# Two late-scaled feed-forward blocks: ACT's loop over up slots written out, and both middle tiles of the last pair ahead of split and modulation

## The chip, the cores and the metric

One core of one Trainium2 chip. The metric is the device time of one execution in microseconds; lower is better.

## The reference, cut to what matters

Two layers of a first block (attention and retention, then a feed-forward), then a second block with context tokens and modulation by a condition vector. The part around the change is the first block's feed-forward:

```python
hf = rms_norm(h_res, ffn_norm_g[l])
gate, up = jnp.split(hf @ w_gate_up[l], 2, axis=-1)
h_res = h_res + (jax.nn.silu(gate) * up) @ w_down[l]
...
mx = jnp.split((s_c @ ada_w[i] + ada_b[i])[:, None, :], N_MOD, axis=-1)
```

The model width is 1024, the hidden width 2816 (22 tiles of 128). There are 272 tokens in layer 0 and 256 in layer 1, and the last line is computed on the side, row by row, while the feed-forwards run.

## The kernel before

**Slots.** Weights come in slots of up to sixteen 128x128 tiles, two buffers b = 0 and 1. SP loads a slot into `raw[b]`, ACT rounds it to `w_hi[b]`, DVE subtracts to get `w_lo[b]` (both are called split in the code), TensorE multiplies three times for each tile: hi by hi, hi by lo, lo by hi (`gemm`, L841 to L843). `raw[b]` may be loaded again once `w_lo[b]` is written; `w_hi[b]` may be written again once TensorE has finished with the slot. Every engine has its own stream of instructions in fixed order, and semaphores join them: `slot_done`, `hi_ready`, `lo_ready`, `evac_done`, `mid_h`, `mid_ready` and others.

**A feed-forward** (`ffn`) has two halves. The first has 12 up slots (a gate tile and an up tile each, six pairs) and then 8 down slots of 12 tiles; the second has 10 up slots and 8 down slots of 10 tiles. An up slot gives one middle tile `mid_hi`, `mid_lo`; a down slot needs all the middle tiles of its half, and TensorE waits for the last two where it comes to them. The matmul of a slot takes its result to the banks `gp[b]`, which DVE must empty (`evac_done`) before slot b is used again.

**Late scaling.** In the feed-forwards f = 0 and f = 1 (layers 0 and 1) the norm's factor is applied behind the matmul. For each up slot DVE does `hidden_scaled` (L2133: `sg` = gate x `ssum`; L2136: `midf` = up x `ssum`), ACT the Silu of `sg` (L1556), DVE `hidden_product` (L2141: `midf` x `sg`), ACT `round_hidden` (L1563: `mid_hi`), DVE `hidden_lo` (L2149: `mid_lo`). DVE's `scaled_slot` strings them together, in this order: `hidden_scaled`, `hidden_lo` of the slot before, `split` of the slot after next (L1951), `hidden_product`. ACT's order for each slot is split (L1461), Silu, `round_hidden`; it runs in a loop of pairs (`act.Fori`), and the last pair stands behind the loop. The other feed-forwards (f = 2 to 5) take the branch `late is None` on ACT and `scaled_by is None` on DVE.

**Modulation.** Between its slots DVE does `ada` (L2103, L2105, L2108): two products with sums over a 128x1024 tile of `ada_w`, which GpSimd's queue loads. In f = 0 and f = 1 there is one for each pair, behind b = 0, in all phases but the last.

**The context norm.** In the second half of f = 1 (`ni == CTX_NORM`) the norm of the context tokens for the next stage is prepared among the slots: `derive` (L2570, L2572), `scaled_half` (L2031: `tn`), ACT's `norm2_half` (L1497: `xn_hi`), DVE's `lo_half` (L2040: `xn_lo`). Behind the last pair DVE clears the sum (L1956), adds the down slot's result to the residual `R` (L2279) and goes on with a tile of the context norm and the split.

Of the kernel before, what the change touches and what calls it, by code (L numbers as in the profile page):

```python
# [52 lines left out]
SIDE_T = 16  # L53
# [91 lines left out]
def build(nc, dram, out):  # L145
    ctx = ExitStack()
    with ctx:
# [182 lines left out]
        CTX_NORM = 4  # L330
# [1124 lines left out]
        def _(act):  # L1455
            A = nc.scalar.activation

            def split(p, b, tiles):
                act.wait_ge(raw_in[b], p * 16 + 16)
                act.wait_ge(slot_done, free_at(2 * p + b))  # L1460
                A(w_hi[b][:, 0:tiles, :], raw[b][:, 0:tiles, :], ACT.Copy).then_inc(hi_ready, 1)  # L1461
# [28 lines left out]
            def norm2_half(ni, l, which, c, ks):  # L1490
                for k in ks:
                    if c == 0:
                        act.wait_ge(t_ready, tiled(ni) + k + 1)
                    else:
                        act.wait_ge(tc_ready, ctx_tiles(ni) + k + 1)
                    a = slice(c * SEQ, (c + 1) * SEQ)
                    A(xn_hi[:, k, a], tn[:, k % 2, a], ACT.Identity, bias=mods[:, l * MOD_T + 3 * which * KT + k, c:c + 1])\  # L1497
                        .then_inc(xch_ready if c else xh_ready, 1)
# [45 lines left out]
            def ffn(p0, n, nxt, ni, late=None):  # L1544

                for half, (up, cnt) in enumerate(((FF_A // 2, FF_A), (FF_B // 2, FF_B))):
                    j0 = (late or 0) * FF_T + (0 if half == 0 else FF_A)

                    def silu(p, j, b):

                        if late is None:
                            act.wait_ge(slot_done, done_at(2 * p + b))
                            A(sg[:, b, 0:n], gp[b][0][:, 0:n], ACT.Silu).then_inc(sg_ready, 1)  # L1553
                        else:
                            act.wait_ge(gate_scaled, j0 + j + 1)
                            A(sg[:, b, 0:n], sg[:, b, 0:n], ACT.Silu).then_inc(sg_ready, 1)  # L1556

                    def round_hidden(p, j, b):
                        if late is None:
                            act.wait_ge(evac_done, done_at(2 * p + b))  # L1560
                        else:
                            act.wait_ge(mid_f, j0 + j + 1)
                        A(mid_hi[:, j, 0:n], midf[:, b, 0:n], ACT.Copy).then_inc(mid_h, 1)  # L1563
                    with act.Fori(0, up - 1) as i:
                        for b in range(2):
                            if late is None:
                                silu(p0 + i, i * 2 + b, b)
                            split(p0 + i + 1, b, SIDE_T)
                            if late is not None:
                                silu(p0 + i, i * 2 + b, b)  # L1570
                            round_hidden(p0 + i, i * 2 + b, b)
                    for b in range(2):
                        if late is None:
                            silu(p0 + up - 1, 2 * up - 2 + b, b)
                        split(p0 + up, b, cnt)
                        if late is not None:
                            silu(p0 + up - 1, 2 * up - 2 + b, b)
                        round_hidden(p0 + up - 1, 2 * up - 2 + b, b)
                        if half == 1 and ni == CTX_NORM:
                            norm2_half(ni, *HALF_MOD[ni], 1, (b,))  # L1580
                    p0 = p0 + up
                    if half == 1 and ni == CTX_NORM:
                        for i in range(KT // 2 - 1):
# [10 lines left out]
                    p0 = p0 + KT // 2  # L1594
# [346 lines left out]
        def _(dve):  # L1941
# [169 lines left out]
            def ffn(p0, f, n, residual, nxt, ni, gate=None, late=(), scaled_by=None):  # L2111
# [15 lines left out]
                for half, (up, cnt) in enumerate(((FF_A // 2, FF_A), (FF_B // 2, FF_B))):  # L2127
# [19 lines left out]
                    def hidden_lo(j, b):  # L2147
                        dve.wait_ge(mid_h, j0 + j + 1)
                        V.tensor_tensor(mid_lo[:, j, 0:n], midf[:, b, 0:n], mid_hi[:, j, 0:n].bitcast(F32),  # L2149
                                        ALU.subtract).then_inc(mid_ready, 1)  # L2150

                    def scaled_slot(i, b, tiles, first=False):

                        hidden_scaled(p0 + i, i * 2 + b, b)
                        if not first:
                            hidden_lo(i * 2 + b - 1, 1 - b)
                        split(p0 + i + 1, b, tiles)
                        hidden_product(p0 + i, i * 2 + b, b)
# [14 lines left out]
                    for b in range(2):  # L2173
                        if scaled_by is None:
                            hidden(p0 + up - 1, 2 * up - 2 + b, b)
                            split(p0 + up, b, cnt)
                            hidden_lo(2 * up - 2 + b, b)
                        else:
                            scaled_slot(up - 1, b, cnt)
                            if b == 1:  # L2180
                                hidden_lo(2 * up - 1, 1)
                        if half == 1 and ni == CTX_NORM:
                            if b == 0:
                                dve.wait_ge(cs_row, 1)
                                derive(0, 0)
                            scaled_half(ni, 1, b)
                            lo_half(ni, 1, b)
                        modulation(2 * half, up - 1, b)
                    p0 = p0 + up
                    if half == 1:  # L2190
                        clear_sum(ni)
# [676 lines left out]
```

## Time and profile before

| | |
|---|---|
| median of 3 runs | 2304.03 us (2303.01 to 2305.49) |
| profiled execution, its time | 2302.83 us |
| profiled execution, its span | 2301.2 us, mean granted clock 0.994 |
| TensorE busy | 2258.3 us (98%) |
| DVE busy | 1462.8 us (64%) |
| ACT busy | 847.0 us (37%) |
| HBM | 149 GB/s over the span |

Times in the rows count from the first instruction of the span. A row of a timeline is: start, duration, engine, line, operation, output <- inputs with shapes, the number of instructions, and in brackets the idle time ahead of it with what ended it. Matmul rows overlap: a matmul of 256 columns starts about 0.12 us after the one before it, though its row shows 0.28.

### The profile page before, as it was taken

The numbers are of one execution on the slowest core, as the hardware profiler recorded it, in microseconds if no ns is written. First come the engines' busy times: TensorE is split into PE (matmuls) and PEld (weight loads), VectorE is DVE, ScalarE is ACT, GpSimd is POOL, SyncE is SP. The second block draws the span as 40 slices with busy tenths as digits, with TensorE's granted clock in tenths as the row PEclk, the third lists the DMA queues.
The fourth block names the chain that finished last, engine by engine and source line by source line (L and its number), as shares of the span: only waits on it lengthen the run. The fifth ranks groups of instructions, "written<-read, shape, count | busy, mean of one in ns | idle before, by whom it ended". The sixth has DMA issues, their size and how long they took to land.

```text
span 2301.2 us, 37388 instructions
## 1 busy us (share of the span) xinstructions
PE 2258.3 (98%) x14172; PEld 2033.1 (88%) x14172; DVE 1462.8 (64%) x2310; ACT 847.0 (37%) x1130; POOL 160.2 (7%) x235
## 2 busy tenths in 40 slices
PE   8999999999999999999999999999999999999998
PEld 8999999999999988888888888888888888879998
DVE  4547777556778787678778767773333346556555
ACT  4445444435634432222432222232212234445443
POOL 0110000130000110001001101000000001000000
PEclk9999999999999999999999999999999999999999
DMA  6225665323665565455335545433233223123553
GB/s 230 98 74 195 206 239 174 124 83 103 210 237 187 180 207 183 164 192 177 106 130 204 182 162 199 160 115 110 77 105 109 71 95 127 56 74 128 173 192 128
DMA packets 65483, 343.21 MB, mean 149 GB/s; under 512 B 7152, under 2 KB 10480, under 8 KB 42608
## 3 DMA queue, kind: packets, MB, share of 16 engines
q1 hardware_dynamic: 44656, 266.47, 33.3%
q0 software_dynamic: 20736, 75.51, 9.8%
q8 instruction: 59, 0.97, 0.2%
q14 instruction: 32, 0.26, 0.0%
HBM read 340.90 MB, written 1.05 MB: 149 GB/s over the span
## 4 chain that ended last, share of the span: by engine, by line
PE 79%; issue 11%; DVE 6%; ACT 3%; DMA 1%; POOL 0%; DVEq 0%; SPq 0%; ACTq 0%; POOLq 0%
PE gpt L841 20%; PE gpt L843 19%; PE gpt L842 19%; DVE w_lo L1951 2%; ACT w_hi L1461 2%; PE gpt L938 1%; PE gpt L766 1%; PE gpt L939 1%; PE gpt L940 1%; PE gpt L767 1%; PE gpt L768 1%; PE mbt L1121 1%; PE gpt L1336 1%; PE gpt L1337 1%; PE gpt L1338 1%
## 5 line engine op out<-in xcount | busy, mean ns | idle before, releaser
L841 PE MATMUL gpt<-xn_hi,w_hi 128*128 128x512 f32 (+2 forms) x2256 | 747.3, 331 | 5.7 <-DVE w_lo L1951 5.7
L842 PE MATMUL gpt<-xn_lo,w_hi 128*128 128x512 f32 (+2 forms) x2256 | 742.8, 329 | 0.0
L843 PE MATMUL gpt<-xn_hi,w_lo 128*128 128x512 f32 (+2 forms) x2256 | 742.7, 329 | 0.0
L1951 DVE TENSOR_TENSOR w_lo<-raw,w_hi 128x2048 fp32r<-128x2048 f32 (+2 forms) x280 | 567.6, 2027 | 249.7 <-ACT w_hi L1461 249.5
L1461 ACT ACTIVATE w_hi<-raw 128x2048 fp32r<-128x2048 f32 (+2 forms) x280 | 476.4, 1702 | 390.9 <-PE gpt L843 356.5
L841 PEld LDWEIGHTS gpt<-xn_hi,w_hi 128*128 128x128 f32 x2256 | 426.5, 189 | 46.6 <-issue 7.1
L842 PEld LDWEIGHTS gpt<-xn_lo,w_hi 128*128 128x128 f32 x2256 | 426.6, 189 | 37.6
L843 PEld LDWEIGHTS gpt<-xn_hi,w_lo 128*128 128x128 f32 x2256 | 426.5, 189 | 37.5
L841 PE MATMUL gpt<-mid_hi,w_hi 128*128 128x512 f32 (+2 forms) x996 | 333.1, 334 | 4.7 <-DVE mid_lo L2149 4.5
L842 PE MATMUL gpt<-mid_lo,w_hi 128*128 128x512 f32 (+2 forms) x996 | 332.2, 334 | 0.0
L843 PE MATMUL gpt<-mid_hi,w_lo 128*128 128x512 f32 (+2 forms) x996 | 332.2, 334 | 0.0
L1553 ACT ACTIVATE sg<-gpt 128x512 f32<-128x512 f32 (+1 forms) x88 | 47.9, 544 | 548.9 <-PE gpt L843 531.4
L841 PEld LDWEIGHTS gpt<-mid_hi,w_hi 128*128 128x128 f32 x996 | 188.4, 189 | 24.4 <-DVE mid_lo L2149 5.7
L842 PEld LDWEIGHTS gpt<-mid_lo,w_hi 128*128 128x128 f32 x996 | 188.5, 189 | 18.3
L843 PEld LDWEIGHTS gpt<-mid_hi,w_lo 128*128 128x128 f32 x996 | 188.5, 189 | 18.2
L2145 DVE TENSOR_TENSOR midf<-sg,gpt 128x512 f32<-128x512 f32 (+1 forms) x88 | 54.7, 621 | 213.1 <-ACT sg L1553 212.5
L2103 DVE CUSTOM_DVE_ANT_0 sqb<-ada_w,cond 128x1024 f32<-128x1024 f32 x144 | 175.7, 1220 | 4.6
L2105 DVE CUSTOM_DVE_ANT_0 ada_w<-ada_w,cond 128x1024 f32<-128x1024 f32 x144 | 175.7, 1220 | 0.0
L555 POOL DMA_DIRECT2D ada_w<-in_ada x144 | 76.6, 532 | 903.4 <-DVE mods L2108 898.3
L2290 DVE SCALAR_TENSOR_TENSOR R<-gpt,gcol,R 128x256 f32 (+1 forms) x100 | 44.4, 479 | 115.5 <-PE gpt L843 114.3
L1563 ACT ACTIVATE mid_hi<-midf 128x512 f32 (+5 forms) x132 | 68.5, 519 | 117.1 <-DVE midf L2141 104.3
L2149 DVE TENSOR_TENSOR mid_lo<-midf,mid_hi 128x512 f32 (+5 forms) x132 | 73.0, 553 | 2.2 <-ACT mid_hi L1563 2.0
(341 smaller groups left out, 2734.5 us busy)
## 6 DMA issues: line engine op xcount, KB each, us to landing
raw<-in_up_a SPq DMA_DIRECT2D x72, 1024.0 KB, 4.7
ada_w<-in_ada POOLq DMA_DIRECT2D x144, 512.0 KB, 3.5
raw<-in_up_b SPq DMA_DIRECT2D x60, 1024.0 KB, 4.8
raw<-in_down_a SPq DMA_DIRECT2D x48, 768.0 KB, 4.3
raw<-in_down_b SPq DMA_DIRECT2D x48, 640.0 KB, 3.9
raw<-in_win SPq DMA_DIRECT2D x16, 1024.0 KB, 4.8
raw<-in_qkv SPq DMA_DIRECT2D x12, 1024.0 KB, 4.8
raw<-in_wout SPq DMA_DIRECT2D x8, 1024.0 KB, 4.8
```

Source lines behind the costliest of these rows:

```text
L555: nc.gpsimd.dma_start(ada_w[r % 2][:, :], dram["ada"][it + i * n + r]).then_inc(ada_in[r % 2], 16)
L841: mm(o, w_hi[b][:, j, :], hi(k), start=(k == 0), stop=False)
L842: mm(o, w_hi[b][:, j, :], lo(k), start=False, stop=False)
L843: last = mm(o, w_lo[b][:, j, :], hi(k), start=False, stop=(k == kt - 1))
L1461: A(w_hi[b][:, 0:tiles, :], raw[b][:, 0:tiles, :], ACT.Copy).then_inc(hi_ready, 1)
L1553: A(sg[:, b, 0:n], gp[b][0][:, 0:n], ACT.Silu).then_inc(sg_ready, 1)
L1563: A(mid_hi[:, j, 0:n], midf[:, b, 0:n], ACT.Copy).then_inc(mid_h, 1)
L1951: V.tensor_tensor(w_lo[b][:, 0:tiles, :], raw[b][:, 0:tiles, :], w_hi[b][:, 0:tiles, :].bitcast(F32), ALU.subtract).then_inc(lo_ready, 1)
L2103: V.tensor_tensor_reduce(sqb[:, 2:4, :].rearrange("p a n -> p (a n)"), ada_w[b][:, :], cond[:, 0, :], 1.0, 0.0, ALU.mult, ALU.add, macc[:, ...
L2105: V.tensor_tensor_reduce(ada_w[b][:, :], ada_w[b][:, :], cond[:, 1, :], 1.0, 0.0, ALU.mult, ALU.add, macc[:, b, 1:2]).then_inc(ada_sum, 1)
L2145: V.tensor_tensor(midf[:, b, 0:n], sg[:, b, 0:n], gp[b][1][:, 0:n], ALU.mult).then_inc(evac_done, 1)
L2149: V.tensor_tensor(mid_lo[:, j, 0:n], midf[:, b, 0:n], mid_hi[:, j, 0:n].bitcast(F32), ALU.subtract).then_inc(mid_ready, 1)
```

## The change

ACT: for the late feed-forwards the loop over the pairs is replaced by the same instructions written out. In the last pair, ACT's order becomes split b = 0, Silu, `round_hidden`, Silu, `round_hidden`, split b = 1, and then both tiles of the context norm. DVE: in the last pair the second slot's `hidden_scaled`, the two `hidden_lo` and its product come ahead of `split` of b = 1, and the context norm's tiles and the modulation of the pair come behind both.

```diff
-                    with act.Fori(0, up - 1) as i:
-                        for b in range(2):
-                            if late is None:
+                    if late is None:
+                        with act.Fori(0, up - 1) as i:
+                            for b in range(2):
                                 silu(p0 + i, i * 2 + b, b)
-                            split(p0 + i + 1, b, SIDE_T)
-                            if late is not None:
+                                split(p0 + i + 1, b, SIDE_T)
+                                round_hidden(p0 + i, i * 2 + b, b)
+                    else:
+                        for i in range(up - 1):
+                            for b in range(2):
+                                split(p0 + i + 1, b, SIDE_T)
                                 silu(p0 + i, i * 2 + b, b)
-                            round_hidden(p0 + i, i * 2 + b, b)
+                                round_hidden(p0 + i, i * 2 + b, b)
                     for b in range(2):
+                        if late is not None and b == 0:
+                            split(p0 + up, b, cnt)
+                        silu(p0 + up - 1, 2 * up - 2 + b, b)
                         if late is None:
-                            silu(p0 + up - 1, 2 * up - 2 + b, b)
-                        split(p0 + up, b, cnt)
-                        if late is not None:
-                            silu(p0 + up - 1, 2 * up - 2 + b, b)
+                            split(p0 + up, b, cnt)
                         round_hidden(p0 + up - 1, 2 * up - 2 + b, b)
-                        if half == 1 and ni == CTX_NORM:
-                            norm2_half(ni, *HALF_MOD[ni], 1, (b,))
+                        if late is not None and b == 1:
+                            split(p0 + up, b, cnt)
+                    if half == 1 and ni == CTX_NORM:
+                        norm2_half(ni, *HALF_MOD[ni], 1, (0, 1))
...
                             hidden_lo(2 * up - 2 + b, b)
-                        else:
-                            scaled_slot(up - 1, b, cnt)
-                            if b == 1:
-                                hidden_lo(2 * up - 1, 1)
-                        if half == 1 and ni == CTX_NORM:
-                            if b == 0:
-                                dve.wait_ge(cs_row, 1)
-                                derive(0, 0)
-                            scaled_half(ni, 1, b)
-                            lo_half(ni, 1, b)
-                        modulation(2 * half, up - 1, b)
+                            modulation(2 * half, up - 1, b)
+                    if scaled_by is not None:
+                        scaled_slot(up - 1, 0, cnt)
+                        hidden_scaled(p0 + up - 1, 2 * up - 1, 1)
+                        hidden_lo(2 * up - 2, 0)
+                        hidden_product(p0 + up - 1, 2 * up - 1, 1)
+                        hidden_lo(2 * up - 1, 1)
+                        split(p0 + up, 1, cnt)
+                        for b in range(2):
+                            if half == 1 and ni == CTX_NORM:
+                                if b == 0:
+                                    dve.wait_ge(cs_row, 1)
+                                    derive(0, 0)
+                                scaled_half(ni, 1, b)
+                                lo_half(ni, 1, b)
+                            modulation(2 * half, up - 1, b)
```

## Rows read from the trace of the kernel before

**Rows 1.** Timeline of ACT, first half of f = 1, one pass of its loop

```profile
580.43 1.28 ACT L1461 ACT_TABLE_LOAD   x1
...
581.73 1.91 ACT L1461 ACTIVATE w_hi<-raw 128x2048 fp32r<-128x2048 f32 x1
...
583.66 1.28 ACT L1556 ACT_TABLE_LOAD   x1
```

**Rows 2.** Timeline of TensorE, first half of f = 1, starts of two slots

```profile
586.10 0.38 PE L841 MATMUL gpt<-xn_hi,w_hi 128*128 128x256 f32 x1 [0.44 <-DVE w_lo L1951]
...
598.76 0.38 PE L841 MATMUL gpt<-xn_hi,w_hi 128*128 128x256 f32 x1 [0.44 <-DVE w_lo L1951]
```

**Rows 3.** Timeline of ACT, second half of f = 1, two splits a pair apart

```profile
701.55 1.91 ACT L1461 ACTIVATE w_hi<-raw 128x2048 fp32r<-128x2048 f32 x1 [0.17 <-PE gpt L843]
...
713.07 1.91 ACT L1461 ACTIVATE w_hi<-raw 128x2048 fp32r<-128x2048 f32 x1 [0.17 <-PE gpt L843]
```

**Rows 4.** Timeline of TensorE, first down slot of the four halves

```profile
262.44 0.28 PE L841 MATMUL gpt<-mid_hi,w_hi 128*128 128x272 f32 x1
...
267.32 0.39 PE L841 MATMUL gpt<-mid_hi,w_hi 128*128 128x272 f32 x1 [0.59 <-DVE mid_lo L2149]
...
364.17 0.39 PE L841 MATMUL gpt<-mid_hi,w_hi 128*128 128x272 f32 x1 [0.86 <-DVE mid_lo L2149]
...
640.99 0.38 PE L841 MATMUL gpt<-mid_hi,w_hi 128*128 128x256 f32 x1 [0.75 <-DVE mid_lo L2149]
...
735.71 0.39 PE L841 MATMUL gpt<-mid_hi,w_hi 128*128 128x256 f32 x1 [2.02 <-DVE mid_lo L2149]
```

**Rows 5.** Timeline of ACT, end of the up slots of f = 0, both halves

```profile
262.70 1.49 ACT L1461 ACTIVATE w_hi<-raw 128x1536 fp32r<-128x1536 f32 x1 [1.92 <-PE gpt L843]
...
266.37 0.43 ACT L1563 ACTIVATE mid_hi<-midf 128x272 fp32r<-128x272 f32 x1 [1.86 <-DVE midf L2141]
...
360.02 1.28 ACT L1461 ACTIVATE w_hi<-raw 128x1280 fp32r<-128x1280 f32 x1 [2.39 <-PE gpt L843]
```

**Rows 6.** Timeline of DVE, end of the up slots of f = 0, first half

```profile
262.72 0.43 DVE L2133 TENSOR_TENSOR sg<-gpt,ssum 128x272 f32<-128x272 f32 x1
263.07 0.43 DVE L2136 TENSOR_TENSOR midf<-gpt,ssum 128x272 f32<-128x272 f32 x1
...
264.22 1.76 DVE L1951 TENSOR_TENSOR w_lo<-raw,w_hi 128x1536 fp32r<-128x1536 f32 x1 [0.38 <-ACT w_hi L1461]
...
265.90 0.43 DVE L2141 TENSOR_TENSOR midf<-midf,sg 128x272 f32<-128x272 f32 x1
...
266.83 0.44 DVE L2149 TENSOR_TENSOR mid_lo<-midf,mid_hi 128x272 fp32r<-128x272 f32 x1 [0.50 <-ACT mid_hi L1563]
```

**Rows 7.** Timeline of DVE, end of the up slots of f = 1, second half

```profile
727.70 0.17 DVE L2570 SCALAR_TENSOR_TENSOR amul<-mods,vec 128x16 f32<-128x16 f32 x1
...
727.99 0.48 DVE L2031 SCALAR_TENSOR_TENSOR tn<-R,amul,mbt 128x256 f32<-128x256 f32 x1
...
729.05 0.48 DVE L2040 SCALAR_TENSOR_TENSOR xn_lo<-tn,mods,xn_hi 128x256 fp32r<-128x256 f32 x1 [0.58 <-ACT xn_hi L1497]
...
729.45 1.22 DVE L2103 CUSTOM_DVE_ANT_0 sqb<-ada_w,cond 128x1024 f32<-128x1024 f32 x1
...
731.93 0.41 DVE L2133 TENSOR_TENSOR sg<-gpt,ssum 128x256 f32<-128x256 f32 x1
...
736.62 0.48 DVE L2040 SCALAR_TENSOR_TENSOR xn_lo<-tn,mods,xn_hi 128x256 fp32r<-128x256 f32 x1 [0.58 <-ACT xn_hi L1497]
...
737.11 0.27 DVE L1956 MEMSET ssum<- 128x256 f32 x1
...
737.96 1.48 DVE L1951 TENSOR_TENSOR w_lo<-raw,w_hi 128x1280 fp32r<-128x1280 f32 x1
```

**Rows 8.** Busy time by stretch (columns in the first row)

```profile
core 0: us, PE busy (x) PEld busy (x) DVE busy (x) ACT busy (x) POOL busy (x), PEclk, DMA share, GB/s
489.60:496.30 6.70, 6.70 (x33) 6.47 (x33) 1.49 (x3) 4.40 (x9) 4.24 (x5) 0.50 0.30 94
731.90:735.30 3.40, 1.78 (x14) 1.49 (x12) 2.92 (x7) 0.83 (x2) 0.00 (x0) 1.00 0.00 0
```

**Rows 9.** DMA issues of the page: KB each, us to landing

```profile
raw<-in_down_a SPq DMA_DIRECT2D x48, 768.0 KB, 4.3
```

## Prediction

> **What bounds the kernel now.** I read the page first: TensorE is busy nearly throughout (the table above), so only a place where it stands still can give time. Next the table of waits of TensorE. The change touches the two feed-forward blocks with late scaling (f = 0 with 272 columns, f = 1 with 256), so I looked for its waits there. It waits for `w_lo` again and again in one loop, the first half of f = 1, and for `mid_lo` once at each of the four passages from up slots to down slots. Then I read ACT's and DVE's timelines at those five places, in order of time.
>
> In the first half of f = 1, every pass of ACT's loop holds two table loads of 1.28 us, one ahead of `w_hi` of b = 0 and one ahead of the Silu [rows 1]. The loops of f = 0 and of the second half of f = 1 hold none. `w_hi` starts 1.30 us late for it, `w_lo` follows it, and the next slot waits: a pair of slots takes 598.76 - 586.10 = 12.66 us [rows 2]. In the second half of f = 1, with the same work and no loads, a pair takes 713.07 - 701.55 = 11.52 us [rows 3], 5.76 a slot or 0.120 a matmul; there TensorE never waits inside the loop. At a passage the first down slot wants `mid_lo` of its last tile, late in all four cases [rows 4].
>
> **The change, part by part.**
>
> *ACT written out.* Order and operations stay, so what can go is the loop's own work and what the loop forces. The loads stand in a loop that is entered with another table set than its end leaves; where entry and end agree (f = 0) there are none. Written out, every Silu after the first finds its set. The Trainium skill (ScalarE activation tables: per-element evaluation and per-set limits, section Table sets in the compiler and the runtime) says that the loads are placed block by block; by that rule they go too.
>
> Worth: from 586.10 on there are eight slots, four pairs, each 12.66 - 11.52 = 1.14 too long [rows 2, 3]: 4.56, I take 4.6. I checked that the stall doesn't return from DVE: with `w_hi` at 580.43, `w_lo` runs from 582.4 to 584.7, and its slot is wanted half a pair's excess ahead of 586.10, at 585.5. After that DVE's order is that of the second half, which has room. The table load of the first Silu stays, hidden ahead of DVE's first scaled tile. The waits for the first pair are DVE's and stay. Elsewhere loop work lies in ACT's idle time: 0. Bounds: 0 if the loads stay, 4.6. **-4.6 us.**
>
> *The last pair, f = 0, first half.* Before: when slot 11 ends (262.7), ACT rounds the weights (`w_hi`), DVE scales two tiles, makes a lo, splits, and only then multiplies at 265.90 and starts `mid_lo` at 266.83 [rows 5, 6]. TensorE waits until 267.32 for it [rows 4] and comes to down slot 1 at 267.8.
> After: DVE needs three operations of 0.35 each (262.72 to 263.07), so the product starts at 263.77; ACT's `mid_hi` follows 0.47 later (265.90 to 266.37), at 264.24; `mid_lo` 0.93 after the product and done at 265.1, wanted at 266.6. That wait goes. But ACT's `w_hi` for down slot 1 now starts as `mid_hi` ends, at 264.6, `w_lo` 1.52 later (262.70 to 264.22) at 266.1, and ends at 267.86. Down slot 0 ends at 262.44 [rows 4] + 36 x 0.125 = 266.95, so TensorE waits for `w_lo`, and with 0.25 us to notice and restart slot 1 runs from 268.1. That is +0.3: the wait has changed hands.
> Next late: the modulation of b = 0 (ada, 2.48 us of DVE [rows 7]), which used to lie ahead of the last slot's end, now lies behind this `w_lo`, at 267.8 to 270.3. Behind it in DVE's queue wait residual 0 and the split of down slot 2, which ends at 272.55; it was wanted at 272.6: +0.15. The loop's own ada comes next and the split of slot 3 ends at 277.4 against 277.3: +0.3. From slot 4 on DVE has caught up. Sum **+0.7**.
>
> *f = 0, second half.* Ten tiles: down slot 0 lasts 30 x 0.125 = 3.77. Counted from the end of the last up slot (360.0 [rows 5]), `w_hi` starts at 1.9, `w_lo` 1.3 later, lasts 1.5 and frees slot 1 at 4.9, where it began at 4.65, two matmuls and a restart behind 364.17 [rows 4]: +0.2. Then ada, the clearing and residual 0 put the split of down slot 2 at 7.7 to 9.2 while slot 1 ends at 8.6: +0.8. Sum **+1.0**.
>
> *f = 1, first half.* As the first, in steps of 0.120: slot 1 +0.25, slot 2 +0.3, slot 3, again behind an ada, +0.5. Sum **+1.1**.
>
> *f = 1, second half.* Here DVE also prepares the context norm. The last up slot ends at 730.4, but DVE comes only at 731.93, after derive, tn, xn_lo and ada [rows 7], and TensorE waits 2.02 for `mid_lo` until 735.71 [rows 4]; down slot 1 starts four matmuls on, with the slow restart, at 736.17, slot 2 30 x 0.120 = 3.6 later, 739.77.
> After: DVE comes at 730.4, the product at 731.4, `mid_lo` is done at 732.8, in time. `w_hi` starts at 732.2, `w_lo` runs from 733.50 to 734.98; slot 1 starts at 735.2, 1.0 earlier, and ends at 738.8. Then DVE has, ahead of the split of down slot 2: derive to tn 0.29, tn to xn_lo 1.06, xn_lo to ada 0.40, ada 2.48, tn to xn_lo again 1.06, to the clearing 0.49, and 0.85 more to `w_lo` (the differences of starts in [rows 7], the 0.49 from 736.62). From 734.9, when DVE is free again, that is 6.63: `w_lo` starts at 741.5, ends at 743.0, and slot 2 runs from 743.25 in place of 739.77. TensorE stands still for 4.3 us. **+3.5**. It isn't given back: the following down slots run at TensorE's own pace.
>
> *Clock.* A pause of 4.3 us is new. The granted clock fell to half in three stretches (6.7 us in [rows 8], one other as long, one twice as long), each after small matmuls; the pause of 2.0 us within 731.9 to 735.3 left it at 1.00 [rows 8]. Bounds for a longer one: 0, as after that pause, and 3.4 (6.7 us at half rate). Ahead of those falls TensorE at least held short matmuls and here it does nothing at all, so I take a fall: if it sets in during the pause, some 4 us of dense matmuls are left at half rate, **+2.0**.
> The Trainium skill (TensorE: Matmul & The Clock Gate, Part 1) says that an idle array is put back to 1.2 GHz and wins 2.4 GHz back only by sustained work; by that rule the fall is sure and the sum is as here, by the 2.0 us pause alone it would be 2.0 lower.
>
> *Loads.* SP's load of the next `raw` waits for `w_lo`. For down slot 3 it starts 1.9 us later; it lands 4.3 us on [rows 9], at 272.2, ACT wants it at 272.9. Cover 0.7 us; a load that lands later than that costs the rest. At the last passage the `raw` of slot 4 is 3.6 later, as are its users: 0. GpSimd's ada loads only shift.
>
> **Sum.** -4.6 + 0.7 + 1.0 + 1.1 + 3.5 = +1.7, with the clock +3.7. On the profiled execution's 2302.83 us that is 2306.5; the median of the runs is 1.2 above that execution, so I predict 2307.7.
>
> **The rivals.**
> 1. *The clock stays up*: 2304.0 + 1.7 = 2305.7. For it: the 2.0 us pause. Against: here the pause is twice as long.
> 2. *The table loads stay* in the written-out part: no -4.6, 2310.3 to 2312.3. For it: only that I don't see the compiler's work; against: f = 0 has none.
> 3. *Faster*: the second wait is not there, as `w_lo` and ada find room, and the four `mid_lo` waits go (0.9, 1.1, 1.0 and 2.3 with restart [rows 4]). -4.6 - 5.3 gives 2294.1. It decides if `w_lo` of down slot 1 is ready before slot 0 ends and the split of slot 2 before slot 1 ends; by the rows it is 0.9 us and at the last passage 4.2 us too late.
> 4. *More late than counted*: `raw` landing late beside ada's loads adds 1 to 3: 2309 to 2311.
>
> **Chances.** Forecast with the fall 0.45 (own range 2305.5 to 2309.5), rival 1 0.25, rival 2 0.08, rival 3 0.10, rival 4 0.12. A measurement of this kernel tells about 0.2% (4.6 us) from no change: 2299.4 and 2308.6. Faster is rival 3 with a little, 0.11; slower is rival 2, nearly all of 4 and a quarter of the forecast, 0.28; within 0.61. The range 2303.5 to 2311.0 leaves out rival 3 and the top of 2.
>
> **What would show it.** A single table load in the first half of f = 1, and slots 5.76 apart there; at the passages TensorE's waits are for `w_lo`, at down slots 1 and 2, the last of them about 4.3 us long, with the clock at half right behind it. The forecast is wrong if table loads stand there in pairs, if DVE is idle where I put ada, or if the wait for down slot 2 of the last passage is under 2 us.

## The result: slower, by more than was forecast

The changed kernel takes 2311.72 us (median of 5 runs; 2310.38 to 2315.16), the kernel before 2304.03 us (now also of 5 runs; 2298.79 to 2305.49). The two medians are 7.7 us apart. The ratio, which is taken over the runs and is not the quotient of the two medians (1.0033), is 1.0044, with a 95% interval of 1.0031 to 1.0058, that is 7 to 13 us. Forecast were 2307.7 us, within 2303.5 to 2311.0, and no measurable change as the likeliest (0.61 against 0.28 for slower): it is slower, and the time lies 0.7 us above the range. The profiled execution took 2310.38 us with a span of 2308.7 us.

The page of the changed kernel, in its section of the costliest groups, has two lines that differ much from before. The last columns are the idle time just before the group and what ended most of it. First the same groups in the kernel before, where TensorE's 4.7 us were mostly for `mid_lo` and no DMA is named for DVE's 4.6 us, then the changed kernel.

```profile
L841 PE MATMUL gpt<-mid_hi,w_hi 128*128 128x512 f32 (+2 forms) x996 | 333.1, 334 | 4.7 <-DVE mid_lo L2149 4.5
...
L2103 DVE CUSTOM_DVE_ANT_0 sqb<-ada_w,cond 128x1024 f32<-128x1024 f32 x144 | 175.7, 1220 | 4.6
```

```profile
L841 PE MATMUL gpt<-mid_hi,w_hi 128*128 128x512 f32 (+2 forms) x996 | 336.3, 338 | 14.0 <-DVE w_lo L1957 13.7
...
L2109 DVE CUSTOM_DVE_ANT_0 sqb<-ada_w,cond 128x1024 f32<-128x1024 f32 x144 | 175.8, 1221 | 9.1 <-DMA ada_w<-in_ada 4.5
```

TensorE waits 14 us at down slots now, and for `w_lo`; and DVE waits for a transfer that was not named there before. TensorE's timeline shows where, one row for each down slot whose first matmul came late (down slots 1, 2, 3; 1, 2; 1, 2, 3; 1, 2 of the four halves). It answers to [rows 4]. 266.79 carries no bracket, but the matmul before it stands 0.28 us ahead, where 0.125 is usual.

```profile
262.03 0.39 PE L841 MATMUL gpt<-mid_hi,w_hi 128*128 128x272 f32 x1 [0.78 <-DVE w_lo L1957]
...
266.79 0.39 PE L841 MATMUL gpt<-mid_hi,w_hi 128*128 128x272 f32 x1
...
273.81 0.39 PE L841 MATMUL gpt<-mid_hi,w_hi 128*128 128x272 f32 x1 [2.25 <-DVE w_lo L1957]
...
363.35 0.40 PE L841 MATMUL gpt<-mid_hi,w_hi 128*128 128x272 f32 x1 [1.05 <-DVE w_lo L1957]
...
367.85 0.39 PE L841 MATMUL gpt<-mid_hi,w_hi 128*128 128x272 f32 x1 [0.47 <-DVE w_lo L1957]
...
636.78 0.38 PE L841 MATMUL gpt<-mid_hi,w_hi 128*128 128x256 f32 x1 [0.90 <-DVE w_lo L1957]
...
641.54 0.38 PE L841 MATMUL gpt<-mid_hi,w_hi 128*128 128x256 f32 x1 [0.19 <-DVE w_lo L1957]
...
648.66 0.38 PE L841 MATMUL gpt<-mid_hi,w_hi 128*128 128x256 f32 x1 [2.55 <-DVE w_lo L1957]
...
734.96 0.38 PE L841 MATMUL gpt<-mid_hi,w_hi 128*128 128x256 f32 x1 [1.37 <-DVE w_lo L1957]
...
742.99 0.58 PE L841 MATMUL gpt<-mid_hi,w_hi 128*128 128x256 f32 x1 [4.18 <-DVE w_lo L1957]
```

The waits for `mid_lo` are gone, all four. Two waits stand out that I hadn't forecast: 2.25 and 2.55 us, each at down slot 3 of a first half. DVE's timeline there (f = 0, first half) shows what DVE waited for; the run two_buf below tests it as the cause.

```profile
261.81 1.22 DVE L2109 CUSTOM_DVE_ANT_0 sqb<-ada_w,cond 128x1024 f32<-128x1024 f32 x1
...
264.22 0.16 DVE L2114 TENSOR_TENSOR mods<-macc,vec 128x2 f32<-128x2 f32 x1
...
264.90 1.75 DVE L1957 TENSOR_TENSOR w_lo<-raw,w_hi 128x1536 fp32r<-128x1536 f32 x1
...
268.76 1.23 DVE L2109 CUSTOM_DVE_ANT_0 sqb<-ada_w,cond 128x1024 f32<-128x1024 f32 x1 [2.10 <-DMA ada_w<-in_ada]
...
271.93 1.75 DVE L1957 TENSOR_TENSOR w_lo<-raw,w_hi 128x1536 fp32r<-128x1536 f32 x1
```

And GpSimd's queue, the load of the next weights of the modulation:

```profile
265.05 0.54 POOL L555 DMA_DIRECT2D ada_w<-in_ada  x1 [18.22 <-DVE mods L2114]
```

In these two blocks the modulation has one buffer, so the next load may start only when the last row product has been taken (`mods`, 264.22). The moved modulation ends late, the load is issued at 265.05, the weights are there at 268.76, and DVE has been ready since 266.65. The split of down slot 3 stands behind it in DVE's queue, ends at 273.68, and TensorE starts at 273.81.

The granted clock answers to [rows 8]. The last column but two is the clock; three of the stretches begin close to one of the three long pauses, the fourth is the place of the old wait for `mid_lo`.

```profile
core 0: us, PE busy (x) PEld busy (x) DVE busy (x) ACT busy (x) POOL busy (x), PEclk, DMA share, GB/s
274.40:277.81 3.41, 3.41 (x18) 3.41 (x17) 3.25 (x4) 0.00 (x0) 0.00 (x0) 0.50 0.85 275
649.90:653.31 3.41, 3.41 (x18) 3.41 (x17) 3.16 (x6) 0.00 (x0) 0.00 (x0) 0.50 0.83 273
742.00:748.83 6.83, 5.84 (x27) 5.85 (x28) 4.44 (x8) 2.06 (x3) 0.00 (x0) 0.50 0.52 184
731.90:735.30 3.40, 2.03 (x18) 1.83 (x17) 2.36 (x5) 1.40 (x2) 0.00 (x0) 1.00 0.01 2
```

**Where the time went.** Matmul by matmul the two kernels do the same on TensorE, so the traces can be laid over each other and the lag read at any matmul. I do this in two stretches: f = 0 from the first matmul of its third up slot to the restart on `xn_hi` behind it (202.11 to 399.45 before, 196.25 to 399.29 after), and f = 1 likewise to the first matmul of f = 2 (573.64 to 762.79 before, 573.45 to 768.80 after). f = 0 takes 5.70 us longer and f = 1 6.20 us, 11.90 in all. The rest of the span is 4.4 us shorter (1914.7 and 1910.3 us). The clock also falls at places that the change doesn't touch: leaving out the last microseconds of the span, it fell there for 27.3 us in the profiled execution before and for 20.5 after. These 6.8 us less at half clock can be worth 3.4 us at most; the remaining 1 us is not explained.

### The profile page after: what moved, and what is told of

Its sections match the earlier page's. It is cut to its first block, busy times and chain, and to the rows that moved or that the text cites. A ratio compares the mean times of both kernels' runs of the same rounds, so it can differ in the third digit from the quotient of the medians.

```text
span 2308.7 us, 37249 instructions
## 1 busy us (share of the span) xinstructions
PE 2259.5 (98%) x14172; PEld 2035.4 (88%) x14172; DVE 1463.1 (63%) x2310; ACT 834.8 (36%) x1121; POOL 161.0 (7%) x235
## 4 chain that ended last, share of the span: by engine, by line
PE 81%; issue 10%; DVE 5%; ACT 3%; DMA 1%; POOL 0%; SPq 0%; DVEq 0%; POOLq 0%; ACTq 0%
PE gpt L841 21%; PE gpt L842 20%; PE gpt L843 20%; DVE w_lo L1957 2%; ACT w_hi L1461 1%; PE gpt L938 1%; PE gpt L766 1%; PE gpt L767 1%; PE gpt L768 1%; PE gpt L939 1%; PE gpt L940 1%; PE mbt L1121 1%; PE gpt L1336 1%; PE gpt L1338 1%; PE gpt L1337 1%
## 5 line engine op out<-in xcount | busy, mean ns | idle before, releaser
L1563 ACT ACTIVATE mid_hi<-midf 128x512 f32 (+4 forms) x132 | 68.5, 519 | 114.5 <-DVE midf L2147 101.6
```

## The experiments

Each run's profile was read in the same two stretches. These sums tell more than the medians, as the rest of the span moves by some us from one execution to the next. Each comes from a single profiled execution, but act_only and halves were profiled twice, and their sums came back within 0.1 us (the two parts within 0.6). One fall of the clock behind a long wait adds 1.5 us or more. The medians of the kernel before were 2304.65 us beside act_only, order_only, ada_back and two_buf, 2302.18 beside halves, silu_first, keep_clock and last_old, and 2303.47 beside the last two; its stretches are those of the one profile. The first four expectations below speak of one stretch, from 202.11 to 762.79 us (560.7 before, 572.5 in the changed kernel). It holds the 174.2 us between the two stretches, which moved with the clock in the runs (178.1 in act_only), so I compare what each expects against before with the last column: -4.6 was expected for act_only and -4.47 came, +16.4 and +14.26 for order_only, -2.8 and -1.25 for ada_back, +3.8 and +1.72 for two_buf.

| kernel | median us (runs) | ratio to before | f = 0 | f = 1 | sum | against before |
|---|---|---|---|---|---|---|
| before | 2304.03 (5) | | 197.34 | 189.15 | 386.49 | |
| changed | 2311.72 (5) | 1.0044 [1.0031, 1.0058] | 203.04 | 195.35 | 398.39 | +11.90 |
| act_only | 2298.23 (11) | 0.9967 [0.9954, 0.9981] | 197.50 | 184.52 | 382.02 | -4.47 |
| order_only | 2316.47 (6) | 1.0052 [1.0032, 1.0072] | 202.97 | 197.78 | 400.75 | +14.26 |
| ada_back | 2300.98 (12) | 0.9981 [0.9969, 0.9994] | 199.18 | 186.06 | 385.24 | -1.25 |
| two_buf | 2303.36 (12) | 1.0005 [0.999, 1.0021] | 198.50 | 189.71 | 388.21 | +1.72 |
| silu_first | 2299.78 (12) | 0.9984 [0.9973, 0.9996] | 197.38 | 185.81 | 383.19 | -3.30 |
| keep_clock | 2307.93 (12) | 1.0023 [1.001, 1.0036] | 201.21 | 191.67 | 392.88 | +6.39 |
| last_old | 2304.14 (12) | 1.0008 [0.9997, 1.002] | 203.75 | 187.84 | 391.59 | +5.10 |
| halves | 2294.98 (12) | 0.9975 [0.996, 0.999] | 196.16 | 183.26 | 379.42 | -7.07 |
| act_only_b | 2297.72 (12) | 0.9978 [0.9963, 0.9993] | 197.81 | 184.31 | 382.12 | -4.37 |
| halves_b | 2295.02 (12) | 0.9968 [0.9953, 0.9983] | 196.67 | 182.69 | 379.36 | -7.13 |

### One part alone: act_only and order_only

act_only is the kernel before with ACT's loop written out for the late blocks, nothing else. order_only is the changed kernel with that loop put back.

```diff
-                    with act.Fori(0, up - 1) as i:
-                        for b in range(2):
-                            if late is None:
+                    if late is None:
+                        with act.Fori(0, up - 1) as i:
+                            for b in range(2):
                                 silu(p0 + i, i * 2 + b, b)
...
+                    else:
+                        for i in range(up - 1):
+                            for b in range(2):
+                                split(p0 + i + 1, b, SIDE_T)
                                 silu(p0 + i, i * 2 + b, b)
-                            round_hidden(p0 + i, i * 2 + b, b)
+                                round_hidden(p0 + i, i * 2 + b, b)
```

> ACT's loop written out, the last pair left in the order of before. My theory, that the table loads in the first half of f = 1 are all that this half of the change gives: the stretch from TensorE's wait in the second up slot of f = 0 (202.11 before, 196.25 after the change) to its wait ahead of the first slot of f = 2 (762.79 and 768.80) takes 560.7 - 4.6 = 556.1 us, slots in that half 5.76 apart, no ACT table load in the loop but one. Ratio about 0.998. The rival, that written-out code costs ACT something elsewhere (fetching, or a changed phase of its waits): 560.7 or more.

> The new order in the last pair alone, ACT's loop kept with its table loads. Theory: the whole loss comes from the order, so the same stretch takes 572.5 + 4.6 = 577.1 us, 16.4 over before; TensorE's wait for down slot 3 in the first halves of f = 0 and f = 1 is again 2.2 to 2.6 us. Ratio about 1.006. Rival, that the two parts work on each other (without the written-out loop DVE arrives with more room): under 574.

act_only is faster: 2298.23 us. Its f = 1 takes 184.52 instead of 189.15 us, and the lag against the kernel before falls from 0 to -4.54 us within the first half of f = 1, in steps of 1.14 us a pair. Its timeline of TensorE keeps the waits of [rows 4] as they were:

```profile
641.51 0.39 PE L841 MATMUL gpt<-mid_hi,w_hi 128*128 128x256 f32 x1 [0.72 <-DVE mid_lo L2153]
...
735.96 0.39 PE L841 MATMUL gpt<-mid_hi,w_hi 128*128 128x256 f32 x1 [2.03 <-DVE mid_lo L2153]
```

order_only is the slowest of all, 14.26 us in the two stretches; its f = 0 shows what the changed kernel shows (202.97 and 203.04). The two parts alone sum to 9.8 us and not to the 11.9 of the whole, and order_only stayed 2.1 us under what was expected, because in its execution the clock fell less: not at all behind the wait of 2.29 us in the first half of f = 1, and for 3.4 us and not 6.8 at the last passage. So the two parts of the change work against each other, and the whole loss is the order's.

### Why the loop was slow: silu_first

The forecast put the 4.6 us on table loads that the loop is forced to make. silu_first keeps the loop and puts a Silu of one column ahead of the second feed-forward. The first one has a Silu just ahead of it already, that of the condition vector, and its loop had no loads. In the kernel before:

```profile
191.20 1.28 ACT L1753 ACT_TABLE_LOAD   x1
192.50 1.91 ACT L1753 ACTIVATE cond<-cond 128x2048 f32<-128x2048 f32 x1
```

The edit:

```diff
                     A(cond[:, :, :], cond[:, :, :], ACT.Silu).then_inc(cond_ready, 1)
+                else:
+                    A(lams[:, 6:7], lams[:, 6:7], ACT.Silu).then_inc(cond_ready, 1)
                 ffn(pl + S_FFN1 // 2, OUT_TOK[L][1], [SIDE_T, SIDE_T], 2 * L + 2, L)
```

> The kernel before with its ScalarE loop kept and one Silu of a single column ahead of the second feed-forward, so that the loop is entered with Silu's table in place. If the 4.6 us of the written-out form are the two table loads of 1.28 us in each pass, the loads vanish from the loop, and the stretch of f = 1 falls from 189.15 to about 184.5 us, as in act_only. The rival is that the loop itself costs the time (its branch and its register work), or that the loads stay in its body whatever comes before it: then the stretch stays at about 189 us.

ACT's timeline has one load, ahead of that Silu, and none in the loop that follows:

```profile
559.81 1.28 ACT L1755 ACT_TABLE_LOAD   x1
561.11 0.20 ACT L1755 ACTIVATE lams<-lams 128x1 f32<-128x1 f32 x1
```

At the end of the up slots of the first half its lag is -4.54 us, as in act_only. The loop costs nothing by itself; what costs is to enter it with another table set than its body leaves. By the Trainium skill (ScalarE activation tables: per-element evaluation and per-set limits, section Table sets in the compiler and the runtime) the loads are placed block by block; both runs agree, with the loads gone from the loop (ten in the first half of f = 1 before, one after). f = 1 ends at 185.81 and not at 184.5, because here the clock fell behind the wait for `mid_lo`, and that cost 1.48 us (the lag went from -4.80 to -3.32):

```profile
core 0: us, PE busy (x) PEld busy (x) DVE busy (x) ACT busy (x) POOL busy (x), PEclk, DMA share, GB/s
728.80:732.21 3.41, 3.41 (x18) 3.41 (x18) 3.34 (x7) 1.76 (x3) 0.00 (x0) 0.51 0.24 101
```

### The wait for the modulation's weights: ada_back and two_buf

ada_back is the changed kernel with the modulation of the last pair in its old place, between b = 0 and b = 1. two_buf leaves it in the new place and loads the weights alternately into both buffers in f = 0 and 1 (DVE's loops over slots are written out there, since the buffer now changes from turn to turn).

```diff
                         scaled_slot(up - 1, 0, cnt)
+                        modulation(2 * half, up - 1, 0)
                         hidden_scaled(p0 + up - 1, 2 * up - 1, 1)
...
                                 lo_half(ni, 1, b)
-                            modulation(2 * half, up - 1, b)
```

```diff
                     if n == 0:
                         continue
+                    if n == 1:
+                        for t in range(it, it + PAIRS[ph]):
+                            pool.wait_ge(ada_used, t + 1)
+                            nc.gpsimd.dma_start(ada_w[t % 2][:, :], dram["ada"][t]).then_inc(ada_in[t % 2], 16)
+                        continue
...
-                        ada(it + i, 0, turns[0] + i)
+                        ada(it + i, (it + i) % 2, (it + i) // 2)
```

> The changed kernel with the modulation of the last pair back in its old place, behind the product of b = 0 and ahead of the last up slot's scaling. Theory (the moved modulation is the loss): the waits for down slots 2 and 3 go in the first three passages, the exchange of mid_lo for w_lo at slot 1 stays (+0.25 each), the pause at down slot 2 of the last passage falls from 4.2 to about 1.8 us, no fall of the clock at a passage. Stretch 560.7 - 4.6 + 0.8 + 1.0 = 557.9 us. Rival (the order of mid tiles and split is the loss by itself): above 562.

> The changed kernel with the modulation left late, but its weights loaded into both buffers by turns in f = 0 and f = 1, so that a load may start one modulation earlier (DVE's loops over these slots are written out for it). Theory (the wait at down slot 3 comes from the ada load that can only start behind the moved modulation, and lands 3.6 us later): DVE's idle time ahead of ada for a DMA goes from 2.1 and 2.4 us to 0, TensorE's wait for down slot 3 of the two first halves from 2.2 and 2.6 us to 0.2 to 0.5, and the clock doesn't fall there; the pause of 4.2 at the last passage stays. Stretch 572.5 - 8.0 = 564.5. Rival (the raw load of slot 3, which lands late, or DVE's own work is what is late): the two waits stay over 1.5 us and the stretch at 570 to 573.

In two_buf each load is issued one modulation earlier, into the other buffer, and DVE goes from `w_lo` straight to the next modulation (row of DVE; the bracket of 268.76 above is gone):

```profile
265.75 1.75 DVE L1965 TENSOR_TENSOR w_lo<-raw,w_hi 128x1536 fp32r<-128x1536 f32 x1
267.42 1.22 DVE L2117 CUSTOM_DVE_ANT_0 sqb<-ada_w,cond 128x1024 f32<-128x1024 f32 x1
```

The waits at down slot 3 are gone, which answers the rival too (they would have stayed over 1.5 us if the `raw` load or DVE's own work were late), and with them the two falls of the clock behind them: the lag stays at 0.20 us from down slot 3 of f = 0 on, where it was 2.85 and then 4.47. Everything else of the new order is still there, among it the last passage:

```profile
735.94 0.38 PE L849 MATMUL gpt<-mid_hi,w_hi 128*128 128x256 f32 x1 [4.18 <-DVE w_lo L1965]
```

The sum is +1.72 us, the ratio 1.0005. ada_back loses the same waits another way, and at the last passage, where the modulation of 2.5 us is no longer in the queue, its pause is 1.70 us instead of 4.18 and no clock falls; its sum is -1.25. Its rival, a stretch above 562 (+1.3), didn't come, but it is still 3.2 us behind act_only. Laid over act_only's trace, its lag grows by 0.3, 0.2 and 0.5 us where waits for `w_lo` at down slot 1 (0.85, 1.01, 1.21 us) stand in place of those for `mid_lo`, in the first three passages. At the last passage slot 1 gives back 0.9 (a wait of 1.14) and the pause at slot 2 costs 1.95, so that 1.1 are lost. Another 0.65 us creep in over the up slots of the second half of f = 0, where no row shows a wait, and the rest in small steps at later down slots; what makes these stays open. So about 2 of the 3.2 us are the order of middle tiles and split by itself.

### The clock: keep_clock

keep_clock is the changed kernel with matmuls whose result nobody reads, where TensorE would stand still.

```diff
+                    first = 0
+                    if f < DEPTH and (half == 0 or f == 1):
+                        first = 2
+                        for s in range(4):
+                            if s == (3 if half == 0 else 2):
+                                keep_clock(4 if half == 0 else 8, mb[0])
+                            gemm(p0 + s // 2, s % 2, cnt, 1, mh, ml, n, mid_ready, f * FF_T + (0 if half == 0 else FF_A))
```

> The changed kernel with matmuls added whose result is never used: four ahead of down slot 3 in the first halves of f = 0 and 1, eight ahead of down slot 2 in the last passage, where TensorE otherwise stands still for the low weights. My theory says that of the changed kernel's 11.9 us in the two stretches the half clock after the three pauses holds 1.7 + 1.7 + 3 us: with the matmuls the clock stays up, the low weights come when they came before, and the stretches take about 398.4 - 6 = 392 us. The rival is that the fall isn't bound to these pauses, or that the added matmuls (about 0.3 us each) cost what they save: 397 to 400 us.

The trace lists each added one as two matmuls. Its timeline ahead of down slot 3 of f = 0 and down slot 2 of the last passage:

```profile
272.56 2.00 PE L692 MATMUL mbt<-tab 128*128 128x272 f32 x8
274.89 0.36 PE L841 MATMUL gpt<-mid_hi,w_hi 128*128 128x272 f32 x1 [0.33 <-issue]
...
735.37 3.83 PE L692 MATMUL mbt<-tab 128*128 128x272 f32 x16
739.74 0.36 PE L841 MATMUL gpt<-mid_hi,w_hi 128*128 128x256 f32 x1 [0.55 <-issue]
```

And the clock over what follows the last passage's pause, to be read beside 0.50 in the changed kernel:

```profile
core 0: us, PE busy (x) PEld busy (x) DVE busy (x) ACT busy (x) POOL busy (x), PEclk, DMA share, GB/s
740.00:746.83 6.83, 6.83 (x59) 6.83 (x59) 5.90 (x11) 2.88 (x5) 0.00 (x0) 1.00 0.59 192
```

Measured from the start of their stretch, the slots behind the added matmuls start within 0.3 us of where they did at slot 3, and 0.6 later at the last passage, once the half clock before it is taken off. So the waiting is still there, and the clock stays at 1.00 in both blocks. 392.88 us against 398.39 is 5.5 us less; the half clock in the changed kernel cost 1.62 + 1.57 + 2.66 = 5.85 by its lags. So the falls hung on the pauses, and their price is as read. What is left over before, 6.4 us, is waiting, after the 4.5 us that the table loads gave.

### The last passage alone: last_old

last_old is the changed kernel with the old order in the second half of f = 1 alone.

```diff
-                        if late is not None and b == 0:
+                        if late is not None and (b == 0 or (half == 1 and ni == CTX_NORM)):
                             split(p0 + up, b, cnt)
...
-                    if scaled_by is not None:
+                    if scaled_by is not None and half == 1 and ni == CTX_NORM:
+                        for b in range(2):
+                            scaled_slot(up - 1, b, cnt)
...
+                    elif scaled_by is not None:
```

> The changed kernel with its new order in the first three passages, and the old order in the last (second half of f = 1). My theory puts 4.2 us of pause for the low weights, in place of 2.0 for the middle tile, and the half clock behind it (about 3 us), on the new order of that passage alone: the stretch of f = 1 falls from 195.35 to about 189 us, and that of f = 0 stays at 203. The rival is that the late load of the modulation's weights in the first half reaches the last passage too, so that the stretch of f = 1 falls by less than 4 us.

f = 1 falls to 187.84 us, 7.5 less than in the changed kernel. f = 0 stays slow, at 203.75; the 0.7 us over the changed kernel's 203.04 are nearly all a fall of the clock at its end (403.2 to 406.6), at small matmuls. The first-half wait is there, the last passage has its 2.0 us for `mid_lo` back, and neither was followed by half clock (granted 1.00 from 656.7 to 660.1 and behind 742.56):

```profile
656.70 0.38 PE L841 MATMUL gpt<-mid_hi,w_hi 128*128 128x256 f32 x1 [2.25 <-DVE w_lo L1957]
...
742.56 0.39 PE L841 MATMUL gpt<-mid_hi,w_hi 128*128 128x256 f32 x1 [2.02 <-DVE mid_lo L2155]
```

About 6 of the 7.5 us are the last passage (its terms below sum to 6.35); the rest, 1.2 us, fits the clock that didn't fall in the first half. The new order there is a loss by itself.

### A version that beats both: halves, and act_only_b beside halves_b

The new order's aim, no wait for `mid_lo`, can be had without moving the modulation and without a late split. halves is act_only with `w_hi` and `w_lo` of the last pair's second slot made in two halves, and the last `mid_lo` between the halves of `w_lo`.

```diff
+                            A(w_hi[1][:, 0:c, :], raw[1][:, 0:c, :], ACT.Copy).then_inc(part_hi, 1)
+                            silu(p0 + up - 1, 2 * up - 1, 1)
+                            A(w_hi[1][:, c:cnt, :], raw[1][:, c:cnt, :], ACT.Copy).then_inc(hi_ready, 1)
...
+                            hidden_scaled(p0 + up - 1, 2 * up - 1, 1)
+                            hidden_lo(2 * up - 2, 0)
+                            hidden_product(p0 + up - 1, 2 * up - 1, 1)
+                            part_lo(part_hi, 2 * f + half + 1, 0, cnt // 2)
+                            hidden_lo(2 * up - 1, 1)
+                            part_lo(hi_ready, 2 * (p0 + up) + 2, cnt // 2, cnt).then_inc(lo_ready, 1)
```

> ScalarE's part written out as in act_only, the modulation in its old place, and only in the last pair the cast of the hidden weights and the subtraction for their low half cut into two halves, so that the second middle tile is made between the two halves of the subtraction. My theory is that what TensorE waits for is the time from the wait for the cast to the last of three tiles on VectorE, and that this order brings the middle tiles earlier without bringing the subtraction's end much later. Then the waits for the middle tile of act_only in the first three passages (0.87, 1.14 and 1.00) go, that of the last passage falls from 2.31 to about 1.0, and the two stretches together take about 382.0 - 4.3 = 377.7 us; ratio to before about 0.995. The rival is that a cut instruction costs its fixed part twice, so that the low weights end 0.3 to 0.6 later in every passage and the wait only changes its name: the stretches then take 381 to 384 us and the ratio is that of act_only, 0.997.

The sequence on DVE at the last passage, and TensorE's waits there:

```profile
721.16 0.42 DVE L2154 TENSOR_TENSOR midf<-midf,sg 128x256 f32<-128x256 f32 x1
721.50 0.82 DVE L2196 TENSOR_TENSOR w_lo<-raw,w_hi 128x640 fp32r<-128x640 f32 x1
722.24 0.42 DVE L2162 TENSOR_TENSOR mid_lo<-midf,mid_hi 128x256 fp32r<-128x256 f32 x1
722.57 0.82 DVE L2196 TENSOR_TENSOR w_lo<-raw,w_hi 128x640 fp32r<-128x640 f32 x1
```

```profile
722.71 0.39 PE L842 MATMUL gpt<-mid_hi,w_hi 128*128 128x256 f32 x1 [0.79 <-DVE mid_lo L2162]
...
723.52 0.38 PE L842 MATMUL gpt<-mid_hi,w_hi 128*128 128x256 f32 x1 [0.19 <-DVE w_lo L2196]
```

DVE has no gap between the four. The two halves of 640 columns take 1.81 us to the next start (721.50 to 723.31), where the one `w_lo` of the changed kernel takes 1.41 (733.33 to 734.74, shown below). Between them the second `mid_lo` has its 0.33, so the cut itself costs 0.07. The waits for `mid_lo` of the first three passages are gone, that of the last is down from 2.03 to 0.79, and short ones for `w_lo` take part of the gain back (0.43 at 365.69, 0.24 at 647.33, 0.19 above). The sum is 379.42: 2.6 us less than act_only, not the 4.3 that I expected, and not the rival's nothing.

Whether 2.6 us are more than the scatter was asked again, both kernels in one comparison.

> The kernel act_only again, to stand in the same comparison as halves_b. Its two stretches take 382.0 us, so against halves (379.4) it should be about 2.6 us slower, if the time outside the two stretches is the same in the mean. Rival: chance falls of the clock elsewhere cover so small a difference, and the two medians lie within 1.5 us of each other in either order.

> The kernel halves again, beside act_only_b. If its 2.6 us in the two stretches (379.4 against 382.0) are a gain of the whole kernel, its median lies 1.5 to 4 us below that of act_only_b, at a ratio to before of about 0.996; stretches 379.4. Rival: the medians lie within 1.5 us of each other.

2297.72 and 2295.02: 2.7 us apart, at sums of 382.12 and 379.36. The intervals of the two ratios overlap, so the times alone don't settle it; the sums, twice the same, do. By the medians halves is faster than the kernel before by 8.5 us in that comparison (ratio 0.9968, so 0.3%) and by 7.2 in its first, with 1 outside both intervals. It was never timed beside the changed kernel, but their sums are 19 us apart.

## Why the prediction was wrong

The terms of its sum, beside the lag between the two traces at the same matmuls (what each adds to it):

| term | forecast | measured |
|---|---|---|
| table loads, first half of f = 1 | -4.6 | -4.54 |
| f = 0, first half: slot 1, slot 2 | +0.3, +0.15 | +0.09, +0.25 |
| f = 0, first half: slot 3 | +0.3 | +2.51 |
| half clock behind it | 0 | +1.62 |
| f = 0, second half: slot 1, slot 2 | +0.2, +0.8 | +0.08, +0.74 |
| f = 1, first half: slot 1, slot 2 | +0.25, +0.3 | +0.05, +0.45 |
| f = 1, first half: slot 3 | +0.5 | +2.80 |
| half clock behind it | 0 | +1.57 |
| f = 1, second half: slot 1, slot 2 | -1.0, +4.5 | -0.75, +4.44 |
| half clock behind it | +2.0 | +2.66 |
| all else in the two stretches | 0 | -0.07 |
| sum | +3.7 | +11.9 |

- **Table loads**: right, in mechanism and size, and shown by two runs with different edits (act_only, silu_first).
- **The exchange of waits** at down slots 1 and 2: right. All eight terms are within 0.25 us.
- **The last passage**: right, the clock apart. The order of operations on DVE was the one forecast: `w_lo` of slot 2 was put 6.63 us behind the one of slot 1 and stands 6.63 behind (741.37 - 734.74), and the pause was put at 4.3 and is 4.18.

```profile
732.17 0.42 DVE L2155 TENSOR_TENSOR mid_lo<-midf,mid_hi 128x256 fp32r<-128x256 f32 x1 [0.48 <-ACT mid_hi L1563]
733.33 1.49 DVE L1957 TENSOR_TENSOR w_lo<-raw,w_hi 128x1280 fp32r<-128x1280 f32 x1 [0.73 <-ACT w_hi L1461]
734.74 0.17 DVE L2581 SCALAR_TENSOR_TENSOR amul<-mods,vec 128x16 f32<-128x16 f32 x1
...
741.37 1.48 DVE L1957 TENSOR_TENSOR w_lo<-raw,w_hi 128x1280 fp32r<-128x1280 f32 x1
```

- **Clock**: a fall at the last passage was forecast at 2.0 and cost 2.66, as the half clock held for 5.8 us behind the restart (742.99 to 748.83). Behind the same pause it held for 3.4 us in order_only and in two_buf and cost 1.6 and 1.5, so that the fall was foreseen, but how near 2.0 came is luck. By the Trainium skill (TensorE: Matmul & The Clock Gate, Part 1) the idle array is put back to 1.2 GHz; the three pauses of 4.18 us (changed, order_only, two_buf) all brought 0.50, which agrees: in the changed kernel it set in during the pause, in the other two 0.5 and 1.1 us behind the restart.
- **The step that failed** is the last sentence of *Loads*: "GpSimd's ada loads only shift." It put the wait for them at nothing, and so the two terms of slot 3 at +0.3 and +0.5 with no fall of the clock behind them. They came to +2.51 and +2.80, and to +1.62 and +1.57 for the clock. The shift was the fault. The load of the next weights can start only when the moved modulation ends, and DVE comes to the next modulation 2.45 us after that (264.22 to 266.65), while a load needs 4.5 (264.22 to 268.76). In the kernel before, DVE's timeline has 8.6 us between the same two points (262.64 to 271.20), so that the load was never seen to matter. I reckoned with the place of the moved instruction in DVE's queue and with the `raw` loads behind it, but not with the load that it releases. The two slots 3 make 4.5 of the 8.2 us that were missing, and the half clock behind them 3.2. two_buf shows the cause (the load let go one modulation earlier, both waits gone), and keep_clock the clock's share.
- **Rival 4** named "`raw` landing late beside ada's loads" and 1 to 3 us. The landing that was late was ada's own, it was late because it was released late and not for company on the wires (3.7 us from its issue at 265.05, beside a median of 3.5 for all these loads on both pages), and it cost 7.7 us with its clock. The `raw` of down slot 3, which the forecast gave 0.7 us of cover, came in time: ACT's `w_hi` of that slot (266.83) waited for TensorE and not for a load. ACT did wait 3.47 us for the `raw` of slot 4 (until 271.79), which the late `w_lo` of slot 2 had released, but this reached nobody, as DVE came to that slot's split only at 273.94, straight from other work.
- **Range**: the sum of the stretches would have put the median at 2304.0 + 11.9 = 2315.9, far above the range; it is 2311.7. The time outside the two blocks, 4.4 us shorter in the profiled execution, is of that size, but 11.9 lies within the interval of 7 to 13 us too, so that 5 runs on either side don't tell a shorter rest from chance. That the median came within 0.7 us of the range is luck: the two blocks lost three times what was forecast for them.

## What to carry to other kernels

When an instruction that consumes a buffer is moved, follow what it releases as well as what waits behind it: the next load starts when it ends, and the distance to the next consumer must be longer than the load takes to land. If there is one buffer, that distance is a deadline of its own, and it doesn't show as a wait in the trace before. A loop whose body ends with another activation table set than it was entered with paid two loads in every pass here; a one-column activation ahead of the loop removed them as well as writing it out did. And a tile that is late beside a large subtraction can go between two halves of it: here the cut cost 0.07 us.

## What the runs showed of the hardware

I hadn't expected that pauses of about the same length are followed by different clocks. Between dense stretches of matmuls the granted clock fell to 0.50 behind four of six waits of 2.25 to 2.55 us (changed twice, order_only and last_old once of two), behind one of five of 2.02 to 2.03 us (silu_first), and behind all three of 4.18 us. A fall of 3.4 us cost 1.5 to 1.6 us. The wait of 2.0 us at the last passage went without a fall in four traces (before, act_only, act_only_b, last_old), so one trace doesn't tell what a pause costs. What decides in each case stays open here. The falls elsewhere in the kernel, at the small matmuls between blocks, lasted 10 to 41 us in sum in the profiled executions. The same kernel shows what they weigh: act_only and act_only_b have sums of 382.02 and 382.12 us, falls elsewhere of 41 and 10 us, and times of 2303.25 and 2292.25 us. So they are likely most of the scatter of single times (2290.6 to 2301.1 for halves_b), which the runs without a profile can't show.
